# A decoder layer on 8 cores: compression keys exchanged by TensorE, own tokens and a gain taken from data on chip, more places for late weights

### What is the reference?

```python
mod = silu(c) @ w_ada + b_ada
sh_m, sc_m, gt_m, sh_f, sc_f, gt_f = split(mod, 6)
h = rmsnorm(x, g_mix) * (1 + sc_m) + sh_m
qa, ka, va, qb, kc, vc, ksl, vsl, kwn, vwn, gl = split(h @ w_in)
o_a = moba_attention(...)                   # 8 heads, block-sparse
k_cmp = rmsnorm(compress(kc, pe_k, w1_k, w2_k)); v_cmp = compress(vc, ...)
# compress: windows of 32 tokens, stride 16, + pe, flattened (32*64) @ w1, gelu, @ w2
o_b = nsa_attention(...)                    # 8 heads, 2 key groups, 3 branches
x = x + gt_m * (concat(o_a, o_b) @ w_out)
h = rmsnorm(x, g_ffn) * (1 + sc_f) + sh_f
x = x + gt_f * ((silu(gate) * up) @ w_down) # FFN width 2816
```

### Which lines change?

The compression keys that stay on their partitions are copied from PSUM straight into `Kst`; the others go to `kcE`, and two matmuls with halves of the identity move them across to the other 64 partitions, from where ScalarE copies them into `Kst`. GpSimd copies the short wrapped end of `Kst`. g_ffn is loaded as two rows and spread over the partitions by two matmuls with ones. The own tokens are turned out of `xs` by eight matmuls with the identity; the constants `shp` are loaded ahead of the first weights. Late halves 12 to 15 go to four more places (two in `biasb`, two in `late_x`, over space of `xs`, `kcE` and `Kst`), the last two of them used once more by halves 20 and 21.

```diff
-        late_slot = lambda h: LATE_AT[h if h < 8 else h % 4]
-        late_sem = lambda h: (s_al[h], 16) if h < 8 else (s_al[h % 4], 16 * ((h - 8) // 4 + 2))
+        LATE_AT += [late_x[:, i, :] for i in range(2)]
+        LATE_PLACE = [*range(8), 0, 1, 2, 3, 6, 7, 8, 9, 0, 1, 2, 3, 8, 9] + [i % 4 for i in range(10)]
...
+            sp.dma_start(shp[:, :], shc).then_inc(s_shc, 16)
             mainw(0)
-            sp.dma_start(shp[:, :], shc).then_inc(s_shc, 16)
...
                 elif kind == "a":
-                    sp.wait_ge(s_lc, 30 + 2 * i)
+                    sp.wait_ge(s_lc, 32 - 2 * i)
...
+                    if kind == "c":
+
+                        sp.wait_ge(s_lc, 22)
...
-                if h >= 8:
-
-                    pool.wait_ge(s_lc, h - 7 if h < 12 else h - 3)
+                if h in (14, 15):
+
+                    pool.wait_ge(s_R, 5)
+                    pool.wait_ge(s_lc, h - 9)
+                elif h >= 8:
+
+                    pool.wait_ge(s_lc, late_before(h))
...
-            pool.wait_ge(s_ev1, 2)
-            for g in range(2):
-                for r in range(2):
-                    pool.dma_start(Kst[64 * r:64 * r + 64, g, :, :], kcE[64 * g:64 * g + 64, r, :, :]
-                                   ).then_inc(s_kstin, 16)
             pool.wait_ge(s_bvd, 64)
             near_in(0)
-            for h in range(8, 11):
+            for h in range(8, 14):
                 late(h)
-            pool.wait_ge(s_kstin, 64)
+
+            pool.wait_ge(s_ev1, 3)
+            nc.gpsimd.tensor_copy(Kst[:, :, :, SEQ // 2:KW], Kst[:, :, :, 0:KW - SEQ // 2]).then_inc(s_R, 1)
+            pool.wait_ge(s_R, 1)
...
+            act.wait_ge(s_bvp, 2)
+            nc.scalar.activation(xof[:, :], ADA[:, :], ACT.Copy)
...
-            act.dma_start(gff[:, :], gain).then_inc(s_gff, 16)
+
+            act.wait_ge(s_mcol, KD)
+            for a in range(2):
+                act.dma_start(grow[64 * a:64 * a + 1, :], gain[a:a + 1, :]).then_inc(s_gff, 16)
...
-                for at, n in ((0, SEQ // 2), (SEQ // 2, KW - SEQ // 2)):
-                    i = nc.scalar.activation(kcE[:, :, b, at:at + n],
-                                             ps[b][:, 0:2 * n].rearrange("p (m r) -> p r m", r=2), ACT.Copy)
+
+                for g in range(2):
+                    h = slice(64 * g, 64 * g + 64)
+                    e = ps[b][h, :].rearrange("p (m r) -> p r m", r=2)
+                    nc.scalar.activation(Kst[h, g, b, 0:SEQ // 2], e[:, g, :], ACT.Copy)
+                    i = nc.scalar.activation(kcE[h, b, :], e[:, 1 - g, :], ACT.Copy)
                 i.then_inc(s_ev1, 1)
...
+            act.wait_ge(s_glp, 2)
+            for g in range(2):
+                h = slice(64 - 64 * g, 128 - 64 * g)
+                i = nc.scalar.activation(Kst[h, g, :, 0:SEQ // 2],
+                                         KEX_BANK[h, :].rearrange("p (b m) -> p b m", b=2), ACT.Copy)
+            i.then_inc(s_ev1, 1)
...
-            act.wait_ge(s_lc, 8)
+            act.wait_ge(s_lc, 14)
             bias_fill(1)
...
-            act.dma_start(xof[:, :], xo).then_inc(s_xo, 16)
...
-                    dve.wait_ge(s_gff, 16)
-                    STT(modl(v), bank[:, :], 1.0, gff[:, :], ALU.add, ALU.mult).then_inc(s_modl, 1)
+
+                    nc.vector.tensor_copy(modl(v), GAIN_BANK[:, :]).then_inc(s_modl, 1)
+                    dve.wait_ge(s_modl, 2)
+                    STT(modl(v), bank[:, :], 1.0, modl(v), ALU.add, ALU.mult).then_inc(s_modl, 1)
...
-            late(14)
+            late(14, 15)
             w_low(2 * KD + 3)
-            late(15)
+            mod_late(V_SCF, ADA)
+            late(16)
             w_low(2 * KD + 4)
             k_norm(1)
             w_low(2 * KD + 5)
-            mod_late(V_SCF, ADA)
-            late(16, 17)
+            late(17)
...
+            pe.wait_ge(s_shc, 16)
+            for kk in range(KD // 2):
+                for a in range(2):
+                    k = kk + KD // 2 * a
+                    pe.wait_ge(s_x[k // 2], 16)
+                    mm = MM(ADA[64 * a:64 * a + 64, P * kk:P * kk + P], xs[:, k, OWN], ident, start=True, stop=True)
+            mm.then_inc(s_bvp, 1)
...
+                if v == V_SCF:
+
+                    pe.wait_ge(s_gff, 32)
+                    pe.wait_ge(s_ev2, 4)
+                    for a in range(2):
+                        r = 64 * a
+                        mm = MM(GAIN_BANK[r:r + 64, :], ones[r:r + 1, 0:64], grow[r:r + 1, :], start=True, stop=True)
                 mm.then_inc(s_red, 1)
+
+            def exchange_keys():
+
+                pe.wait_ge(s_ev1, 2)
+                pe.wait_ge(s_ksq, 4)
+                for g in range(2):
+                    o = 64 * g
+                    mm = MM(KEX_BANK[o:o + 64, :], ident[:, 64 - o:128 - o], kcE[:, :, :].rearrange("p b m -> p (b m)"),
+                            start=True, stop=True)
+                mm.then_inc(s_glp, 1)
...
+                elif kk == 1:
+                    exchange_keys()
...
-                    pe.wait_ge(s_R, 4)
+                    pe.wait_ge(s_R, 5)
...
-                    if kk == 2:
+                    if kk == 1:
                         reduce_late(V_SCF, ADA)
```

More of the change, by code:

```diff
@@ L74, in view, with layer @@
     return bass.AP(ap.tensor, ap.offset + off, [list(ap.ap[0])] + dims)
-def layer(nc, xT, xo, cols, shc, oneh, rel, off, gain, ada_e, ada_l, wkv1, wkv2, wq, w1, wo, gu0, gu1, dn,
+def layer(nc, xT, cols, shc, oneh, rel, off, gain, ada_e, ada_l, wkv1, wkv2, wq, w1, wo, gu0, gu1, dn,
           wgl, w2, out):
@@ L112, in layer @@
         mod0 = sb("mod0", [P, HALF])
-        gff = sb("gff", [P, HALF])
+        xof = sb("xof", [P, HALF])
         rsb = sb("rsb", [P, SEQ])
@@ L130, in layer @@
             wlo = sb("wlo", [P, 2, PH_W[0]], F32R, c)
-        xof = sb("xof", [P, HALF])
+        sb("spare", [P, HALF])
         h2T = xof[:, :].rearrange("p (k t) -> p k t", t=TOK)
@@ L167, in layer @@
         with ExitStack() as c:
-            kcE = sb("kcE", [P, 2, 2, KW], F32, c)
+            late_x = sb("late_x", [P, 2, D], F32, c)
+        with ExitStack() as c:
+            kcE = sb("kcE", [P, 2, SEQ // 2], F32, c)
+            sb("kcE_spare", [P, 4 * KW - SEQ], F32, c)
             Kst = sb("Kst", [P, 2, 2, KW], F32, c)
@@ L193, in layer @@
         mrow = mixT[:, 0:4, :].rearrange("p k t -> p (k t)")
+        grow = mixT[:, :, :].rearrange("p k t -> p (k t)")
         sel = shp[:, S_SEL:S_SEL + 1]
@@ L200, in layer, with late_sem, late_before @@
         LATE_AT += [biasb[:, 2 * i:2 * i + 2, :].rearrange("p j n -> p (j n)") for i in range(2)]
-        late_slot = lambda h: LATE_AT[h if h < 8 else h % 4]
-        late_sem = lambda h: (s_al[h], 16) if h < 8 else (s_al[h % 4], 16 * ((h - 8) // 4 + 2))
-        s_par, s_shc, s_rel, s_gl, s_w2, s_xo, s_off, s_gff, s_bvd, s_kstin = map(
-            sem, "par_in shc_in rel_in gl_in w2_in xo_in offs_in gff_in bias_dram kcv_moved".split())
+        LATE_AT += [late_x[:, i, :] for i in range(2)]
+        LATE_PLACE = [*range(8), 0, 1, 2, 3, 6, 7, 8, 9, 0, 1, 2, 3, 8, 9] + [i % 4 for i in range(10)]
+        late_slot = lambda h: LATE_AT[LATE_PLACE[h]]
+        LATE_SEM = [p if p < 8 else p - 4 for p in LATE_PLACE]
+        def late_sem(h):
+            n = sum(LATE_SEM[i] == LATE_SEM[h] for i in range(h + 1))
+            return s_al[LATE_SEM[h]], 16 * n
+        def late_before(h):
+            return max(i for i in range(h) if LATE_PLACE[i] == LATE_PLACE[h]) + 1
+        s_par, s_shc, s_rel, s_gl, s_w2, s_off, s_gff, s_bvd = map(
+            sem, "par_in shc_in rel_in gl_in w2_in offs_in gff_in bias_dram".split())
         s_x = [sem(f"x{i}_in") for i in range(4)]
@@ L213, in layer @@
         s_eps, s_init, s_silc, s_pre, s_gvd, s_bvp, s_bvs, s_sq, s_sqd, s_ssp, s_xstd, s_xrec, s_rsp, s_rsb = map(
-            sem, "eps_set pool_init silc_done pre_done gv_done bv_psum bv_sbuf xsq xsq_added xss_psum xstd xrec xrs_psum xrs"
+            sem, "eps_set pool_init silc_done pre_done gv_done bv_x_psum bv_sbuf xsq xsq_added xss_psum xstd xrec xrs_psum xrs"
             .split())
@@ L219, in layer @@
         s_qev, s_qss, s_qst, s_qr, s_qn, s_glp, s_gle, s_sig, s_qtp, s_qbd = map(
-            sem, "q_evac q_ss q_std q_rec q_normed gates_psum gates_evac gates_done qT_psum q_blocks".split())
+            sem, "q_evac q_ss q_std q_rec q_normed gates_keys_psum gates_evac gates_done qT_psum q_blocks".split())
         s_ksq, s_kss, s_kstd, s_kr, s_kn, s_kT, s_kTe = map(
@@ L254, in layer @@
         Q_BANK, ADA, MISC = ps[4], ps[6], ps[7]
-        S_BANK = [ps[2], ps[3]]
+        S_BANK, GAIN_BANK = [ps[2], ps[3]], ps[3]
         T_BANK = [ps[5], ps[4]]
         NSA_BANK, MOBA_BANK = ps[0], ps[1]
-        O_BANK = MOBA_BANK
+        O_BANK, KEX_BANK = MOBA_BANK, ps[5]
         Y_BANK = [ps[0], ps[3]]
@@ L445, in _ @@
                     nc.gpsimd.tensor_tensor(R[:, kv, :, g, :], win, pe_, ALU.add).then_inc(s_R, 1)
```

(22 more changed lines are left out.)

### What did one profiled run look like?

How to read it: one execution, slowest core, us unless ns; L and a number is a source line. 1 busy time by engine, 2 the same in 40 slices (tenths; PEclk the granted TensorE clock), 3 DMA queues, 4 the chain that set the end, 5 groups by cost and what they waited for, 6 DMA issues and landing times.

```text
span 267.2 us, 3327 instructions; the slowest of 8 cores (264.3 to 267.2 us)
## 1 busy us (share of the span) xinstructions
PE 227.8 (85%) x1280; PEld 134.4 (50%) x1280; DVE 121.2 (45%) x223; ACT 88.2 (33%) x174; POOL 32.0 (12%) x57
## 2 busy tenths in 40 slices
PE   3277999979999999899998994994899999977664
PEld 0055776657855488476784652441333334444332
DVE  0535676647660975546946979804800001100002
ACT  5423233313741076819518545441200001000000
POOL 6004000000425303000201101100000000000000
PEclk9998999999999999999999999998599999999979
DMA  7999999999999999999999999999999999999981
GB/s 176 304 334 337 322 339 343 325 320 330 312 294 317 331 326 343 323 344 344 319 305 284 315 339 319 345 341 338 345 337 350 344 314 320 347 340 351 348 279 42
DMA packets 18512, 84.73 MB, mean 317 GB/s; under 512 B 2443, under 2 KB 3116, under 8 KB 12608
## 3 DMA queue, kind: packets, MB, share of 16 engines
q1 hardware_dynamic: 12552, 65.42, 74.8%
q0 software_dynamic: 5120, 18.17, 20.1%
q10 hardware_dynamic: 824, 0.92, 1.2%
HBM read 83.64 MB, written 0.33 MB: 314 GB/s over the span
## 4 chain that ended last, share of the span: by engine, by line
PE 61%; DMA 26%; DVE 8%; ACT 2%; issue 2%; SPq 1%; DVEq 0%
PE ps L1029 21%; PE ps L1294 13%; DMA main<-dn_dram 12%; DMA main<-ada_e_dram 9%; DMA xs<-xT_dram 4%; PE ps L1040 3%; PE ps L1171 3%; PE ps L1050 3%; PE ps L1224 3%; PE ps L1101 2%; PE ps L990 2%; PE ps L1128 1%; PE ps L1139 1%; DVE acc_l L744 1%; DVE L L888 1%
## 5 line engine op out<-in xcount | busy, mean ns | idle before, releaser
L1029 PE MATMUL ps<-whi,hhi 128*128 128x512 f32 x96 | 40.0, 417 | 1.2 <-ACT VB L581 1.2
L1029 PE MATMUL ps<-whi,hlo 128*128 128x512 f32 x96 | 37.6, 392 | 0.0
L1029 PE MATMUL ps<-wlo,hhi 128*128 128x512 f32 x96 | 37.5, 391 | 0.0
L744 DVE SCALAR_TENSOR_TENSOR acc_l<-ring_a,silc,acc_l 128x1024 f32<-128x1024 f32 x24 | 30.7, 1280 | 7.9 <-DMA ring_a<-ada_l_dram 7.4
L479 ACT ACTIVATE whi<-wraw 128x512 fp32r<-128x512 f32 (+1 forms) x20 | 14.2, 712 | 36.6 <-PE ps L1029 22.6
L1029 PEld LDWEIGHTS ps<-whi,hhi 128*128 128x128 f32 x96 | 18.2, 189 | 11.9 <-issue 6.1
L422 POOL DMA_DIRECT2D ring_a<-ada_l_dram x28 | 15.2, 548 | 72.5 <-DVE acc_l L744 47.9
L726 DVE TENSOR_TENSOR wlo<-wraw,whi 128x512 fp32r<-128x512 f32 (+1 forms) x20 | 15.8, 792 | 10.9 <-ACT whi L479 10.9
L1029 PEld LDWEIGHTS ps<-whi,hlo 128*128 128x128 f32 x96 | 18.0, 188 | 4.1
L1029 PEld LDWEIGHTS ps<-wlo,hhi 128*128 128x128 f32 x96 | 18.1, 189 | 3.2
L968 DVE TENSOR_TENSOR actn<-ps,sil 128x512 f32<-128x512 f32 (+1 forms) x3 | 1.9, 647 | 38.6 <-ACT sil L672 38.6
(11 more groups left out here) (185 smaller groups left out, 367.1 us busy)
## 6 DMA issues: line engine op xcount, KB each, us to landing
ring_a<-ada_l_dram POOLq DMA_DIRECT2D x28, 512.0 KB, 11.7
main<-ada_e_dram SPq DMA_DIRECT2D x8, 1024.0 KB, 23.0
main<-wq_dram SPq DMA_DIRECT2D x4, 1024.0 KB, 23.6
main<-w_dram SPq DMA_DIRECT2D x4, 1024.0 KB, 21.5
main<-wo_dram SPq DMA_DIRECT2D x4, 1024.0 KB, 15.1
ringz<-gu_dram SPq DMA_DIRECT2D x4, 1024.0 KB, 16.4
main<-gu_dram SPq DMA_DIRECT2D x4, 1024.0 KB, 23.2
main<-dn_dram SPq DMA_DIRECT2D x4, 1024.0 KB, 33.1
```

The costliest lines, as they stand in the source:

```text
L744: ins = STT(acc_l[:, :], w_, s_, acc_l[:, :], ALU.mult, ALU.add)
L1029: mm = MM(bank[:, :], H[h][:, kk, P * t:P * t + P], split(p, w)[:, c0:c0 + 512], start=(kk == 0 and i == 0), stop=(kk == KD - 1 and i == 2))
```

### How long did it take before?

| what | value |
|---|---|
| device time, 3 runs | 271.12 us median (270.76 to 271.72) |
| profiled execution: its own time / span of its slowest core | 269.13 us / 267.2 us |
| spans of the 8 cores | 264.3 to 267.2 us |
| PE, DVE, ACT, POOL busy | 227.8, 121.2, 88.2, 32.0 us |
| moved by DMA | 84.73 MB in 18512 packets, mean 317 GB/s |
| chain that ended last | PE 61%, DMA 26%, DVE 8%, ACT 2% |

### What was expected?

The prediction took total DMA bytes over rate as the bound: 3.3 us for bytes plus 0.8 us for rate, 4.1 us, less 0.8 us for idle DMA time, gave 271.1 - 3.3 = 267.8 us, range 265.4 to 270.7 us.

### Did it help?

The edit cost 0.78% of the run time.

| | before | changed |
|---|---|---|
| device time, median | 271.36 us (6 runs) | 273.21 us (6 runs) |
| ratio | | 1.0078, 95% interval 1.0047 to 1.0109 |
| the same two kernels on a third chip, median | 268.65 us (19 runs) | 272.84 us (5 runs), ratio 1.0127 (1.0078 to 1.0177) |
| profiled span of the 8 cores | 264.3 to 267.2 us | 267.1 to 270.5 us |
| moved by DMA, slowest core | 84.73 MB | 83.66 MB |

The medians take in every run, while the ratios, and the steps in us worked out from them, leave out runs in the slower state; on a second chip, used further down, cores 4 to 7 were in it in every run of every kernel, so its runs are compared on cores 0 to 3. The changed kernel is slower on both chips where the two were timed side by side, by 0.8% and 1.3%. The bytes went as planned, 1.07 MB less; the time went the other way.

The account below looks back on a forecast made before the run.

Parts of the forecast that it names:

- The bytes: Kst moves, gain and own-token loads: 1.06 MB less to transfer, worth 3.3 us at some 325 GB/s.
- a better rate: While Kst and gain travelled, DMA ran at 302 instead of about 325 GB/s: another 0.8 us saved in those 11 us.
- The four more places: Four more late halves in flight, 2 MB or 6 us of traffic, should fill most of the idle DMA time.
- TensorE is later by about 1 us in freeing slots.: Added products, in a stage where TensorE is full, make it free slots about 1 us later.
- both pairs: Exchange and gain rows on TensorE: a pair of 512-column products each, 0.5 us a pair, 1 us together.
- ScalarE and VectorE get a copy or two with room: The added copies on ScalarE and VectorE, about 0.6 us, were said to fit with room.
- The last stage has slack for it.: At the end, in the FFN, TensorE's lateness of about 1 us was said to be absorbed by slack.
- The other side: Slots freed by TensorE, not bytes, set transfer starts; saved bytes become idle DMA time: about 272.5 us; slower by over 0.3% 0.08.

### Why was the prediction wrong?

Forecast were 267.8 us in 265.4 to 270.7 us, faster with a chance of 0.81; measured were 273.21 us, slower by 0.8%.

**The main cause.** Moving the exchange to TensorE and ScalarE made TensorE late, in two ways. First, the four transfers had held GpSimd up until phase 1 was done. Without them it started 2.4 MB of attention bias tiles (`near`) and late halves at 55 us instead of 71 us or later. On the slowest core of the changed kernel's first profile ScalarE then waited 4.6 us for the first weight of phase 2, with phase 1's results still in PSUM behind it. With GpSimd's wait alone put back, the ratio to the old kernel fell on the third chip from 1.0127 to 1.0056, which is 1.9 us, and the first queries product came 1.2 us earlier. The same early start made alone in the old kernel brought waits of 3.0 to 4.7 us for that weight on the four cores compared, and 1.1 us in their span. Second, the exchange itself: with the transfers back as well the ratio fell to 0.9973, another 2.2 us, and the median from 270.31 to 267.98 us, under the 268.65 us of the kernel before. With the exchange on TensorE ScalarE had taken 2.6 us instead of 1.24 us for the compression copies, so that TensorE was busy 1.2 us less from 68 to 79 us, and the exchange products took 1.03 us. That is 2.2 us, and the first FFN product came 2.3 us later. How the 4.1 us part between the two is rough: on cores at a mean clock of 0.96 and more the wait returned 2.4 us and the old exchange 0.6 us, on those under 0.95 it was 1.7 us each, and the kernel with the wait put back had more cores under 0.95 (46 of 72 against 20 of 72). The exchange by transfers was not run without GpSimd's wait in the changed kernel.

**The bytes.** Right in amount: 1.06 MB forecast, 1.07 MB measured. That they are worth 3.3 us, and 0.8 us more for a better rate, was the term by which the forecast fell under the old time, and it failed: the DMA engines did not end earlier but rested. From 145 to 150 us they moved 52 GB/s in the changed kernel where the old one moved 321 on the same core. Those 5 us alone give back (321 - 52) / 321 x 5 = 4.2 us. The first FFN weights start when TensorE has ended phase 3, which was 8.5 us later on that core (148.75 us against 140.22 us), and SyncE had nothing else left to load.

**The four more places.** They were said to fill such gaps. On core 3 the old kernel started late halves at 142.8, 146.8 and 151.8 us; the changed one started none between 142.4 and 154.8 us, though by 142.4 us it had started no more than 26 of the 32 and the old one 25. With transfers back and the places kept the late halves pause alike (135.2 to 147.7 us on core 5), but TensorE was on time, the FFN weights started at 141.6 us, and no slice there fell under 308 GB/s. What the places, the gain rows and the own tokens are worth one by one was not measured; with transfers back, the three together made the kernel 0.27% faster than before (ratio 0.9973, interval 0.9951 to 0.9995).

**"TensorE is later by about 1 us in freeing slots."** This is the step that failed most. The first FFN product came 6.9 us later in the first profile (194.7 us against 187.8 us, means of eight cores), and 4.1 us later in the profile on the third chip (191.9 us). Part of the 6.9 us is clock: from 94 to 115 us six of the eight cores ran at 0.87 to 0.94 in the first profile, where the old kernel's profile and the one on the third chip had 1.00 on every core. The products were under-costed by half: 1 us was forecast for both pairs, but the exchange took 1.03 us and the gain rows 1.00 us. The forecast took 88 records of TensorE, in 22.02 us, for 88 products; each such float32 product is recorded as two, so a pair costs 1 us and not 0.5 us. Left out altogether were the order of GpSimd's work and the copies behind which phase 2 waits; these were put at nothing. "ScalarE and VectorE get a copy or two with room" held for their sums (ScalarE 91.0 us busy of 270.5) and not for that moment.

**"The last stage has slack for it."** At full clock it had: in the profile of the changed kernel on the third chip six cores with the FFN at 0.95 to 1.00 still ended with a wait of 31 to 34 us for the last weights, and yet cores of their mean clock (0.96 and more) ended later than in the old kernel on that chip, at 266.7 us against 265.0 us. The two cores at a mean clock under 0.95 ran the FFN at 0.81 to 0.83, between the two levels of 1.2 and 2.4 GHz, and their chains ended with TensorE alone. In the old kernel cores under 0.95 ended at 265.3 us, level with the others; that fits an end set by the last weights, but it was not profiled there. In the changed kernel they ended at 269.2 us. Their slack was used up: a core that began the FFN 3.1 us later than one of the kernel with transfers, at nearly the same clock, had a span 3.5 us longer. And the slowest of eight cores is what is timed. On the first chip 41 of the changed kernel's 48 cores had a mean clock under 0.95; the clocks of the old kernel's runs beside them are not on record, so how much of the 0.8% is clock there stays open.

**The other side.** The rival outcome of the forecast, 272.5 us, had TensorE set the slots and the saved bytes turn into idle DMA time. That part is what happened, and slower by over 0.3% had been given a chance of 0.08. That 272.5 us lies near 273.21 us is partly luck: it counted waits for the exchanged keys and the gain rows, and the waits that came were for a weight and for copies out of PSUM; from 84 to 140 us, after the exchange, TensorE's one wait over 1 us on the cores looked at (1.2 us, for another copy) is there with transfers too.

The first weight's lateness agrees with what the Trainium skill, "DMA: Bandwidth & Descriptors", section "Queues, rings and completion order", states: each DMA engine takes turns between the queues that it has work for, packet by packet. By that a burst on GpSimd's queue slows SyncE's, and the trace agrees: on core 3 the first two weights of phase 2 took a median of 28.0 us to land instead of 22.5 us. The copies agree with "ScalarE: Activation LUTs", section "What ACT_TABLE_LOAD costs", by which an ACTIVATE on 128 partitions with immediate scale and bias takes 186 ns plus 0.833 ns per element of a partition. For 256 elements that gives an estimate of 0.40 us; a copy of 64 partitions with 256 elements took 0.37 us here, one of 128 partitions with 512 elements about 0.60 us, and the same data in eight copies of half the partitions took 2.6 us instead of 1.24 us.

### What carries over to other kernels?

When a transfer is removed, look for what its wait held back: an engine that is free earlier starts its next loads earlier, and they may crowd out the loads that the bottleneck needs next. Fewer bytes shorten a kernel only if the queues stay fed to the end; check in which stretch the next loads are released by the engine that the change makes later. Judge the slack of the last stage at the lowest clock that any core shows, for the slowest core sets the time. Before pricing a product from a timeline, see how many records of it the trace holds. Before moving data across partitions on TensorE, count the copies out of PSUM on both sides of it, at the place where the next phase waits for those banks.

### What did the runs show of the hardware?

In one execution of the changed kernel the granted clock from 205 us to the end was 0.81 on cores 2 and 3, in every stretch of 5 us, while it was 0.95 to 1.00 over the FFN on the other six. A mean clock under 0.95 comes pair by pair, and in the old kernel too: 40 of its 144 cores (eight in each of 18 runs) on that chip, 12 of 32 in the changed kernel, 46 of 72 with the wait put back and 20 of 72 with the transfers back as well; on the first chip it was 41 of 48 for the changed kernel. Whether the later, denser TensorE work raises that share, or the chip's condition at the time, these runs do not settle.
